# A cap on the weight transfers in flight over the last sixteen blocks of a streaming-encoder kernel

**Trace summary.** How to read it: one execution, slowest core, us unless ns; L and a number is a source line. 1 busy time by engine, 2 the same in 40 slices (tenths; PEclk the granted TensorE clock), 3 DMA queues, 4 the chain that set the end, 5 groups by cost and what they waited for, 6 DMA issues and landing times.

```text
span 756.9 us, 8172 instructions; the slowest of 8 cores (755.2 to 756.9 us)
## 1 busy us (share of the span) xinstructions
PE 741.7 (98%) x3222; PEld 509.7 (67%) x3222; DVE 314.5 (42%) x422; ACT 259.1 (34%) x352; POOL 176.1 (23%) x84
## 2 busy tenths in 40 slices
PE   8999999999999999999999999999999999999985
PEld 6888788888888888888887445788644343643341
DVE  4775213344211333433577976988212112411101
ACT  5643223232211332243522994787200000320011
POOL 0154454445443534444323000000000000000000
PEclk9999999999999999999999999999999999999999
DMA  9994333232323221001495999999999999999994
GB/s 267 319 333 150 134 114 108 84 112 83 112 84 111 84 93 47 1 1 55 134 323 188 314 306 337 336 344 321 341 342 340 334 342 338 330 347 339 341 333 136
DMA packets 35045, 165.76 MB, mean 219 GB/s; under 512 B 3904, under 2 KB 4288, under 8 KB 24768
## 3 DMA queue, kind: packets, MB, share of 16 engines
q1 hardware_dynamic: 34496, 164.77, 64.8%
q10 hardware_dynamic: 512, 0.47, 0.3%
HBM read 164.96 MB, written 0.26 MB: 218 GB/s over the span
## 4 chain that ended last, share of the span: by engine, by line
PE 91%; DMA 5%; DVE 2%; ACT 1%; issue 0%; SPq 0%; DVEq 0%
PE bank L1566 17%; PE bank L1568 17%; PE bank L1567 17%; PE bank L1651 10%; PE bank L1673 9%; PE bank L1660 5%; DMA raw_act<-weights_dram 4%; PE bank L1731 4%; PE bank L1699 2%; PE bank L1690 2%; PE bank L1693 2%; PE bank L1769 1%; DMA raw_early<-weights_dram 1%; PE bank L1746 1%; PE bank L1771 1%; PE bank L1606 1%
## 5 line engine op out<-in xcount | busy, mean ns | idle before, releaser
L1566 PE MATMUL bank<-hg_hi,w_hi 128*128 128x512 f32 x384 | 149.9, 390 | 0.0
L1568 PE MATMUL bank<-hg_hi,w_lo 128*128 128x512 f32 x384 | 149.4, 389 | 0.0
L1567 PE MATMUL bank<-hg_lo,w_hi 128*128 128x512 f32 x384 | 149.4, 389 | 0.0
L549 POOL TENSOR_TENSOR w_lo<-raw_early,w_hi 128x1024 fp32r<-128x1024 f32 x30 | 74.0, 2467 | 132.7 <-ACT w_hi L710 132.7
L549 POOL TENSOR_TENSOR w_lo<-raw_first,w_hi 128x1024 fp32r<-128x1024 f32 (+1 forms) x30 | 69.8, 2327 | 85.9 <-ACT w_hi L710 85.9
L1567 PEld LDWEIGHTS bank<-hg_lo,w_hi 128*128 128x128 f32 x384 | 72.1, 188 | 15.3 <-issue 0.2
L1566 PEld LDWEIGHTS bank<-hg_hi,w_hi 128*128 128x128 f32 x384 | 72.1, 188 | 15.1 <-issue 0.2
L1568 PEld LDWEIGHTS bank<-hg_hi,w_lo 128*128 128x128 f32 x384 | 72.1, 188 | 14.9
L1103 DVE TENSOR_TENSOR tmp<-bank,norms 128x512 f32<-128x512 f32 x44 | 30.0, 689 | 108.2 <-PE bank L1568 108.1
L680 POOL TENSOR_TENSOR rs<-mean_sq,minus_half 128x1 f32<-128x1 f32 x6 | 5.7, 957 | 273.5 <-DVE mean_sq L1396 273.5
L1566 PE MATMUL bank<-act_hi,w_hi 128*128 128x512 f32 x176 | 68.6, 390 | 0.4 <-DVE act_lo L1172 0.4
(11 more groups left out here) (283 smaller groups left out, 1048.6 us busy)
## 6 DMA issues: line engine op xcount, KB each, us to landing
raw_early<-weights_dram SPq DMA_DIRECT2D x62, 512.0 KB, 11.5
raw_hg<-weights_dram SPq DMA_DIRECT2D x20, 1024.0 KB, 13.0
raw_act<-weights_dram SPq DMA_DIRECT2D x19, 1024.0 KB, 16.3
raw_ring<-weights_dram SPq DMA_DIRECT2D x15, 1024.0 KB, 14.0
raw_first<-weights_dram SPq DMA_DIRECT2D x22, 512.0 KB, 3.2
raw_early<-weights_dram SPq DMA_DIRECT2D x10, 1024.0 KB, 14.1
raw_more<-weights_dram SPq DMA_DIRECT2D x17, 512.0 KB, 7.6
h<-weights_dram SPq DMA_DIRECT2D x8, 1024.0 KB, 15.8
```

Of the source, the lines that this page charges most:

```text
L549: unit.tensor_tensor(lo[:, cols], raw(b)[:, cols], hi[:, cols].bitcast(F32), ALU.subtract).then_inc(done, 1)
L1566: nc.tensor.matmul(dst, hi, x_hi[:, k, :], start=(k == 0), stop=False)
L1567: nc.tensor.matmul(dst, hi, x_lo[:, k, :], start=False, stop=False)
L1568: mm = nc.tensor.matmul(dst, lo, x_hi[:, k, :], start=False, stop=(k == k_tiles - 1))
```

**Starting point.**

- median of 3 runs: 760.95 us
- profiled execution, its own time: 758.65 us
- its span on the slowest core (core 4): 756.9 us
- spans of the eight cores: 755.2 to 756.9 us
- granted TensorE clock, mean per core: 0.997 to 1.000
- PE busy: 741.7 us (98%)
- DVE, ACT, POOL busy: 314.5, 259.1, 176.1 us
- DMA: 165.76 MB, mean 219 GB/s
- DMA rate, 40 slices, from slice 23 to the last but one: 323 down to 188, then mostly 306 to 347 GB/s

**Reference program.**

```python
def swiglu(x, w_gu, w_down):
    g, u = jnp.split(x @ w_gu, 2, axis=-1)      # 1024 -> 2 x 2816
    return (jax.nn.silu(g) * u) @ w_down        # 2816 -> 1024
...
        h = h + 0.5 * swiglu(rmsnorm(h, ffn_norm[layer, 1]), ffn_w_gu[layer, 1], ffn_w_down[layer, 1])
...
    return rmsnorm(h, final_norm)
```

**Patch.** From block N_BLOCKS - 16 on, SyncE waits, before it issues a block (or a pair that begins with it), until the transfer that holds the block four ahead has landed whole. The waits for the place stay. A transfer's semaphore rises by 16 when it has landed, and LOADS counts the transfers into a place up to a block; the second block of a pair is covered by the semaphore of the first.

```diff
+IN_FLIGHT, IN_FLIGHT_FROM = 4, N_BLOCKS - 16
...
+            def wait_ahead_landed(b):
+
+                if b >= IN_FLIGHT_FROM:
+                    ahead = b - IN_FLIGHT - (b - IN_FLIGHT in SECONDS)
+                    sp.wait_ge(raw_loaded[PLACE[ahead]], 16 * LOADS[ahead])
+
             def load_two(b):
 
+                wait_ahead_landed(b)
                 wait_left_by_mixer(b)
                 wait_left_by_mixer(b + 1)
...
             def load(b):
+                wait_ahead_landed(b)
                 wait_left_by_mixer(b)
```

**After the run.** The kernel needs nearly the same time, 0.4% more.

The kernel with the cap takes 764.08 us (median of 7 runs) against 760.61 us for the kernel before in the same series: the ratio is 1.004, with a 95% interval of 1.0028 to 1.0052, so it is slower by 0.4%. Two of the seven runs (828.34 and 849.13 us) and one of the seven before (801.0 us) fell into a slower state that any kernel here shows now and then: the ratios, and all medians from here on, leave such runs out, and the medians of the others are 763.58 and 760.59 us.

What follows compares the result with a forecast made beforehand. The prediction took the weight stream to bound the kernel's end, narrowly. From 761 us it took 4 for smaller stragglers and added 2 for small gaps: 759 us, 8 times in 10 between 754.5 and 766.

Steps and rivals of the forecast that it cites:

- What bounds the end: At the kernel's end the weight stream bounds, narrowly; TensorE waits for block pairs from 725 us, about 5 us together.
- the cap leaves the stream nearly full, with 2 us of gaps: Last sixteen blocks: stream nearly full; slowest engine holding back transfers costs perhaps 0.3 us in some seven steps, about 2 us.
- The round trip of a pair: Under the cap: 3.1 + 1.7 us, with 0.7 for wait and issue 5.5 us, less than 6.2 us under way.
- The gain of up to 4 us from engines held together: Stream's end: engines within four blocks shrink stragglers; data done by 744.8 at 340 GB/s, against about 748: up to 4 us.
- The way in which it could end on the other side: Last 8 MB: engines drift 2 us or more within a transfer, round trip 7.5 us, 5 us longer, about 765 us.

Runs made afterwards that it cites:

- the four caps: Kernel before plus one wait at N-16, cap of eight, four over last 48, or twenty run down to four: 791.38, 791.41, 791.10, 790.79 us beside 790.66.

**Why the prediction was wrong.**

**The main cause.** The time grew because the change drains a deep queue once, down to the slowest DMA engine. When the cap set in, some twenty blocks lay queued, and in them the sixteen engines had drifted apart. SyncE waited 24.2 us until the slowest engine had finished its part of the transfer waited for, and only one pair stood behind that one. The others had emptied both: on the slowest core the stream ran at 33 GB/s and a DMA share of 0.08 for 5 us. A kernel with this one wait and no other took 767.39 us, against 764.52 with none and 767.59 with the whole cap (a quarter of TensorE's columns left out in all three), so it alone brought 2.9 of 3.1 us. With eight blocks between instead of four the hole went, and the ratio to the kernel before was 0.9993.

**How the drain costs time.** The hole is only a part of it. In the last 33.6 MB of the stream, as a mean of eight cores, the change adds 3.6 us in which an engine idles ahead of the last 8 us (6 us on the slowest core), and 2.2 us because the packets themselves take longer; it saves 2.1 us of idle time in the last 8 us. That makes the 3.7 us by which this stretch grew (102.6 to 106.3). With the one wait alone the three terms are 3.2, 1.4 and -2.5. That the packets take longer is seen in the rates: between 728 and 746 us, with the quarter of the columns left out, the DMA share was 0.97 to 1.00 without a wait and 0.94 to 1.01 with the one wait, and the engines moved 330 to 340 and 279 to 325 GB/s.

**What bounds the end: right.** The prediction said that the weight stream bounds it. A quarter of TensorE's columns taken away in the last two feed-forwards and what lies between them changed the time by a ratio of 1.0003. It held where TensorE was granted nearly its full clock; on a chip where it was granted 0.94 to 0.97 the kernel before took 790.7 us, and with the one wait TensorE there waited for no weight block from 690 us on.

**That the cap leaves the stream nearly full, with 2 us of gaps: wrong, and this is the step that failed.** The prediction took a round trip of 5.5 us for a pair and 6.2 us of data under way, and so about 0.3 us of gap at each of seven steps. It put the draining of the backlog at nothing. In place of its 2 us the runs show 5.8 as the mean of the cores: 3.6 us of idle engines and 2.2 us of longer packets. Where the cap set in, the engines had been drifting apart in a queue of twenty blocks that nothing had held together: the slowest engine of core 1 still moved 0.16 MB, its part of about five blocks, when the others were dry. The Trainium skill, in "DMA: Bandwidth & Descriptors", section "Why a DMA increments its semaphore by 16 and not by 1", says that a transfer runs on up to sixteen engines that finish independently, and that only the full count means that all data has landed. The trace agrees: in the last 5 of the 24 us of the wait little more than one engine in sixteen worked. The core with 5.9 us of hole took 762.4 us, those with 2.4 us took 756.8 and 757.1.

**The round trip of a pair: too short.** The prediction gave it 1.7 us of fixed time and 3.1 us of data. Under the cap the pairs of the slowest core took 7.0 to 8.2 us from issue to landing (medians by place), more than the 6.2 us of data under way. With the cap over 48 blocks the stream therefore ran at 291 to 312 GB/s behind the drain where it ran at 334 to 338 without, and 32 more blocks under it cost 3.9 us, 0.12 us a block. In the change itself, with sixteen blocks under the cap, all that comes behind the one wait added 0.2 us to the median time, which is that of the slowest core, and 1.5 us to the mean span of a core, where the one wait had added 1.8. So the steps cost the average core nearly as much as the drain, but the drain makes the slowest core slow.

**The gain of up to 4 us from engines held together: right in kind, too large.** The prediction's own figures (748 against 744.8 us) give 3.2. The engines did finish closer together: an engine idled 1.1 us instead of 3.2 in the last 8 us of the stream, 2.1 us gained. The drain and the longer packets cost more than that, so nothing of it reached the time.

**The way in which it could end on the other side: near in the number, in part by luck.** The prediction named engines drifting by 2 us or more within a transfer, a round trip of 7.5 us, and 5 us lost over the last 8 MB, for 765 us. The time was 763.6 us (764.1 as the median of all seven runs), inside the range given but on the side not forecast, and round trips of 7.0 to 8.2 us were measured. But the last 8.4 MB took only 0.9 us longer (29.0 against 28.1, mean of the cores): most of the loss lay ahead of them, at the drain, which this way did not name.

**What is left open.** Which engine lags, and why, no view shows by engine. Why packets take longer behind the drain is open too. With the one wait the queue filled again there, from 6 to 9 us until landing for the first pairs to 22 to 24 us for the last whole block, and the share of the engines was full; no run varied this by itself.

**What to carry to other kernels.**

A wait on a transfer's semaphore waits for the slowest of sixteen DMA engines, so before a long queue is cut, compare what stays queued behind the transfer waited for with the engines' lag: here one pair (3 us) was too little for a lag that left the others dry for 5 us, and six blocks (9 us) were enough. Bringing the engines level moves their idle time from the end into the middle; by itself it gains little (3.2 us added and 2.5 saved with the one wait), and a full DMA share does not mean the full rate, so read the GB/s beside it. A cap that lets the queue stay full costs nothing and, as here, may bring nothing either. When the metric is the slowest core, read the stretch on all cores: holes of 2.4 us were hardly seen and that of 5.9 us set the time.

**What the runs showed of the hardware.**

- One DMA engine nearly alone on its core moved about 28 GB/s (a DMA share of 0.07); with all sixteen at work each had about 21 (340/16):

```profile
719.30:722.80 3.50, 2.94 (x16) 0.90 (x12) 0.91 (x2) 0.38 (x1) 0.00 (x0) 1.00 0.07 28
```

- In the 18 us from 728 on, with a quarter of TensorE's columns left out, nearly full engines (DMA shares of 0.94 to 1.01) moved 330 to 340 GB/s on the eight cores where the queue had never run dry, and 279 to 325 on those where it had, between 714 and 726 us.
- The kernel before took 760.6, 764.4, 765.6 and 790.7 us in four series. In the last one, on another chip than the rest, TensorE was granted 0.94 to 0.97 of its clock on the mean of a core, and none of the four caps moved the time by more than 0.13% (the largest ratio was 1.0013).
- After TensorE had been busy for 3.24 of 6 us (725 to 731, core 1 of the change) its granted clock fell to 0.50, the level of 1.2 GHz, as these rows of the windows show:

```profile
725.00:731.00 6.00, 3.24 (x16) 0.96 (x15) 0.29 (x1) 0.28 (x1) 0.00 (x0) 0.98 0.98 285
731.00:733.00 2.00, 2.00 (x11) 1.85 (x9) 0.00 (x0) 0.00 (x0) 0.00 (x0) 0.50 0.90 139
```

  The sixteen small matmuls there took 3.42 us (from 731.15) instead of the 1.91 of the kernel before, whose row is below. It was hidden: TensorE waited for weights another 4.4 us (1.00, 2.58 and 0.86) before its end.

```profile
728.92 1.91 PE L1806 MATMUL bank<-tab,tmp 128*64 128x128 f32 x16
```
